# Window attention's low-part score products on 64 rows, in alternating halves of the array

## What was changed

The four products with the keys' high parts stay as they are and come first, one for each head. Behind them come the four products with the keys' low parts, which now read only the 64 rows on which the query's high part lies. That half alternates from head to head, so the stores of the queries put high and low parts on halves by head, and the keys' low part is stored to both halves. The four stores of zeros at the start are gone, and two stores of the keys' low part are added.

```diff
+def query_half(g, c, part):
+    return (g + c + part) % 2
...
             def store_query(c):
...
-                        to = ((1 - g) if part else g) * HEAD
+                        to = query_half(g, c, part) * HEAD
...
             def store_gathered(part):
...
-                    to = ((1 - g) if part else g) * HEAD
                     for c in range(GROUP):
-                        at = g * HEAD + c * ROT
+                        to, at = query_half(g, c, part) * HEAD, g * HEAD + c * ROT
...
             def store_keys():
...
                     sp.dma_start(kl_d[own, g, :], low[own, :]).then_inc(rope_stored, 16)
+                    sp.dma_start(kl_d[other, g, :], low[own, :]).then_inc(rope_stored, 16)
...
-            for g in range(2):
-                for part in range(2):
-                    row = (1 - g) * HEAD + part * HEAD // 2
-                    sp.dma_start(kl_d[row:row + HEAD // 2, g, :], sin[ROT:ROT + HEAD // 2, :]).then_inc(zero_stored, 16)
...
-                    sp.wait_ge(rope_stored, 16 * (6 + 2 * HEADS))
-                    sp.wait_ge(zero_stored, 16 * 4)
+                    sp.wait_ge(rope_stored, 16 * (8 + 2 * HEADS))
...
             def scores(gr):
...
                     pe.matmul(score_bank(gr, h), q_stack[:, g, h, :], kwin_hi[:, g, win_cols(gr)],
                               start=True, stop=False)
-                    pe.matmul(score_bank(gr, h), q_stack[:, g, h, :], kwin_lo[:, g, win_cols(gr)],
+                for h in range(GROUP):
+                    half = query_half(g, h, 0)
+                    rows = slice(half * HEAD, (half + 1) * HEAD)
+                    pe.matmul(score_bank(gr, h), q_stack[rows, g, h, :], kwin_lo[rows, g, win_cols(gr)],
                               start=False, stop=True).then_inc(scored, 1)
...
             def high_query(c):
...
-                    act.wait_ge(rope_stored, 16 * 6)
+                    act.wait_ge(rope_stored, 16 * 8)
```

More of the change, by code:

```diff
@@ L415, in hybrid_layer @@
         raw_stored = [sem(f"raw_stored{j}") for j in range(4)]
-        v_turned, v_made, zero_stored = sem("v_turned"), sem("v_made"), sem("zero_stored")
+        v_turned, v_made = sem("v_turned"), sem("v_made")
         q_landed, kh_landed, kl_landed = sem("q_landed"), sem("kh_landed"), sem("kl_landed")
```

## The program it belongs to

```python
kw = jnp.concatenate([kp[:, :nb], kp[:, 1:nb + 1], kp[:, 2:]], axis=2)   # the block and its neighbours
scores = jnp.einsum('bnqhgd,bnkhd->bnhgqk', qb, kw) * (dh ** -0.5)
scores = jnp.where(valid, scores, -jnp.inf)
m = jnp.maximum(jnp.max(scores, axis=-1, keepdims=True), sink_l)
p = jnp.exp(scores - m)
p = p / (jnp.sum(p, axis=-1, keepdims=True) + jnp.exp(sink_l - m))
out = jnp.einsum('bnhgqk,bnkhd->bnqhgd', p, vw)
```

## Baseline

| what | value |
|---|---|
| time, median of 3 | 919.9 us |
| profiled execution, its time | 919.68 us |
| profiled execution, its span | 917.8 us |
| TensorE, matmuls busy | 904.2 us (99%) |
| VectorE busy | 669.7 us (73%) |
| ScalarE busy | 442.4 us (48%) |
| GpSimd busy | 451.3 us (49%) |
| granted TensorE clock, mean | 0.994 of full speed |
| score matmuls | 128, of which 64 with the keys' low parts |

### Profiler output for the unedited kernel

The page is one execution under the profiler, slowest core; times in us unless marked ns, Lnnn a source line. Parts: engine busy times, 40 slices in busy tenths (PEclk is TensorE's granted clock), DMA queues, the critical chain, the costliest instruction groups (busy, mean ns, idle before and its releaser), DMA issues.

```text
span 917.8 us, 12875 instructions
## 1 busy us (share of the span) xinstructions
PE 904.2 (99%) x4352; PEld 760.9 (83%) x4352; DVE 669.7 (73%) x1081; ACT 442.4 (48%) x866; POOL 451.3 (49%) x304
## 2 busy tenths in 40 slices
PE   9999999999999999999999999999999999999995
PEld 8788888888888888888888888888888888888784
DVE  5697976666666667666584278888896457999887
ACT  7645364444545466545454434343443553444341
POOL 3557744444444444444447644444452645678452
PEclk9999999999999999999999999999999999999998
DMA  8365636353535443734445222222232965740423
GB/s 288 120 151 173 171 131 207 110 173 113 169 115 162 124 122 122 206 126 132 138 161 161 93 81 81 81 81 81 81 92 77 335 231 180 255 151 0 157 97 137
DMA packets 97184, 129.97 MB, mean 142 GB/s; under 512 B 15200, under 2 KB 55008, under 8 KB 97120
## 3 DMA queue, kind: packets, MB, share of 16 engines
q1 hardware_dynamic: 97120, 129.16, 44.5%
HBM read 93.21 MB, written 33.55 MB: 138 GB/s over the span
## 4 chain that ended last, share of the span: by engine, by line
PE 95%; DVE 3%; ACT 1%; issue 1%; DVEq 0%; POOL 0%; ACTq 0%; POOLq 0%
PE pm L978 19%; PE pm L977 19%; PE pm L976 19%; PE pm L1303 3%; PE pm L1302 3%; PE pm L1304 3%; PE sa L1303 2%; PE sa L1302 2%; PE sa L1304 2%; PE pv L1216 2%; PE sa L1106 2%; PE pm L988 1%; PE pm L992 1%; PE pm L989 1%; PE sa L1196 1%; PE pm L1223 1%
## 5 line engine op out<-in xcount | busy, mean ns | idle before, releaser
L869 POOL TENSOR_TENSOR ring<-spots,ring 128x512 fp32r<-128x512 f32 x234 | 335.3, 1435 | 394.6 <-ACT ring L1348 383.0
L976 PE MATMUL pm<-hc_r,ring 128*128 128x512 f32 x784 | 308.3, 393 | 0.0
L978 PE MATMUL pm<-hc_r,ring 128*128 128x512 f32 x784 | 305.8, 390 | 0.0
L977 PE MATMUL pm<-hc_r,ring 128*128 128x512 f32 x784 | 305.7, 390 | 0.0
L1348 ACT ACTIVATE ring<-spots 128x512 fp32r<-128x512 f32 x234 | 146.6, 629 | 283.0 <-PE pm L978 175.5
L978 PEld LDWEIGHTS pm<-hc_r,ring 128*128 128x128 f32 x784 | 147.2, 188 | 30.9
L976 PEld LDWEIGHTS pm<-hc_r,ring 128*128 128x128 f32 x784 | 147.3, 188 | 29.2 <-issue 0.3
L977 PEld LDWEIGHTS pm<-hc_r,ring 128*128 128x128 f32 x784 | 147.4, 188 | 29.0
L1302 PE MATMUL pm<-hc_r,ring 128*128 128x512 f32 x128 | 49.9, 390 | 0.0
L1303 PE MATMUL pm<-hc_r,ring 128*128 128x512 f32 x128 | 49.8, 389 | 0.0
L1304 PE MATMUL pm<-hc_r,ring 128*128 128x512 f32 x128 | 49.8, 389 | 0.0
(11 more groups left out here) (268 smaller groups left out, 1695.5 us busy)
## 6 DMA issues: line engine op xcount, KB each, us to landing
spots<-in_w SPq DMA_DIRECT2D x116, 256.0 KB, 3.3
raw_d<-area SPq DMA_DIRECT2D x72, 256.0 KB, 2.0
area<-raw_d SPq DMA_DIRECT2D x24, 512.0 KB, 3.6
area<-in_x SPq DMA_DIRECT2D x16, 512.0 KB, 4.7
spots<-in_wup SPq DMA_DIRECT2D x24, 256.0 KB, 4.3
spots<-in_wout SPq DMA_DIRECT2D x20, 256.0 KB, 3.8
area_r<-q_d SPq DMA_DIRECT2D x8, 512.0 KB, 4.7
area<-raw_d SPq DMA_DIRECT2D x16, 256.0 KB, 3.5
```

What stands on the lines that cost most here:

```text
L869: nc.gpsimd.tensor_tensor(ring_part(n, 1), operand(n), ring_part(n, 0).bitcast(F32), ALU.subtract).then_inc(lo_made, 1)
L976: pe.matmul(bank, hi, moving_hi(k), start=(k == 0), stop=False)
L977: pe.matmul(bank, hi, moving_lo(k), start=False, stop=False)
L978: mm = pe.matmul(bank, lo, moving_hi(k), start=False, stop=(k == HC - 1))
```

## On the chip

The kernel needs nearly the same time, 0.24% more.

The changed kernel takes 922.27 us (median of 15 runs, 921.19 to 923.54) against 920.0 us before (15 runs, 918.64 to 921.31). The ratio is 1.0024 with a 95% interval of 1.0016 to 1.0033: slower by 2.3 us, about 1.5 to 3.0 us.

The account below looks back on a forecast made before the run. TensorE was taken to bound the kernel. From 920.0 us, 5.2 us saved by paired low products less 2.2 us for passages gave a net gain of 3.0 us: 916.9 us, range 914.3 to 921.0 us.

Parts of the forecast that it names:

- TensorE sets the end: Whole kernel: TensorE has 95% of the chain that ended last, so score-stage savings in its queue count almost in full.
- Low products in opposite halves run side by side: Score stage: neighbouring low products, 10.4 us in total, run in pairs and save half, 5.2 us.
- A passage between full and half rows: Score stage: each of 32 changes between full and half rows costs an estimated 0.07 us, 2.2 us in all.
- the emptied pipeline: Score-stage passages: fully emptying TensorE's pipeline would show up to 0.16 us each time, 5.1 us in all.
- a whole product: Score-stage passages: emptied pipeline plus a visible weight load, some 0.33 us each, 10.6 us in all, giving 925.3 us.
- The two stores more: Before the score stage: two added stores come well ahead of the first scores; no cost was counted for them.
- The softmax has 2.3 us of room: Between last scaling and transposes: 2.3 us of room, so the first head's mask starting some 0.5 us later costs nothing.

## Review

### Why the prediction was wrong

The changed kernel got slower by 2.3 us where 3.0 us of gain were forecast. The main cause is that both costs of the change were set too low. Going from products on 128 rows to products on 64 rows and back, called a passage here, costs 0.19 us each time, 6.0 us in all, and eats the whole gain of the paired products (5.4 us). And two more stores, ahead of the stores of the queries, make TensorE wait once, for 1.3 us.

- *TensorE sets the end.* Right: it stayed busy for 98% of the span, and both losses are time on it. With the low products on half the rows but in one half only, the trace fell 6.0 us behind that of before between the first and the last group of scores, and the kernel took 5.2 us more.
- *Low products in opposite halves run side by side, worth 5.2 us.* Right, in mechanism and size. Between the first and the last group the trace fell 6.0 us behind with all low products of a group in one half, and 0.65 us with neighbours in opposite halves, so the pairs gave back 5.4 us. The Trainium skill ("TensorE: Matmul & The Clock Gate", part 3) states that matmuls in different row groups run concurrently, and these traces agree: the two of a pair start 3 ns apart, and four products took 0.55 us in pairs and 0.88 us one after the other.
- *A passage between full and half rows shows 0.07 us, 2.2 us in all.* This is the step that failed, a term of the sum that was sized without a row. It measured 0.19 us with two passages in a group (0.37 us more on an inner group of four heads) and 0.19 us with eight (1.55 us more); the 32 of the change make 6.0 us. It lay between the two bounds the prediction had worked out, the emptied pipeline (0.16 us) and a whole product (0.33 us), and well above the estimate. The trace splits it in two. The first product behind a passage starts 0.26 us behind the one before it, where 0.17 us is usual. And the next one starts about 0.10 us later than usual again (on the way back 0.34 us behind the first, where 0.23 us is usual). Around an inner group the weight loader stands idle for 0.25 us at each passage, and the load starts only together with its own matmul, which lasts 0.50 us instead of 0.39 on the way back. The Trainium skill ("TensorEngine Tiling (Array Packing)", key properties) states that a change of tiling mode drains TensorE. The traces agree in part: the overlap of the two products at a passage falls from 0.16 us to 0.07 us by their modelled ends, not to nothing, and the late load comes on top.
- *The two stores more come well ahead of the first scores and cost nothing.* Wrong, worth 1.3 us here; the term was put at nothing without a row for it. They are ahead of the scores, but in the same queue ahead of the query stores and gathers, and ScalarE's split of the second query waits for them to land. The gathers and the split came about 3 us later, GpSimd's low parts of the weights 3.7 us later (98.96 against 95.27), and a matmul of the projections waited for them. With the stores changed alone and the matmuls as before the kernel took 921.8 us against 919.93 (1.6 us slower by the ratio) and showed the same wait, of 1.5 us there, and nothing was lost between the first and the last group of scores; with the two added stores moved behind the last query store as copies within DRAM the wait was gone and the time was 920.24 us, while the 0.65 us between those groups stayed. The step looked at who reads the stored rows, not at who stands behind the stores in their queue or waits for them to land.
- *The softmax has 2.3 us of room.* Right: the scaling ends 2.3 us ahead of the transposes after the change as well, and no transpose in that stage waits.

The terms as measured, 6.0 - 5.4 + 1.3 = 1.9 us, give 921.9 us against 922.27 measured, and the interval of the ratio leaves 1.5 to 3.0 us. What stays open is a wait of 0.4 us for GpSimd near 833 us in the profiled execution of the changed kernel, around which this profile falls another 0.95 us behind that of before. The kernel with the two stores moved behind the last query store has it as well and yet takes 920.24 us. The kernels with the stores changed alone, with all low products in one half, and with each low product right behind its high one do not have that wait, though the first of them falls 0.4 us behind there too. Its cause was not looked for, and a part of the 2.3 us may be its.

### What to carry to other kernels

Matmuls on part of the rows are worth it only in runs long enough to pay for the way in and out: here a passage cost 0.19 us, a pair of 384-column products in opposite halves saved about 0.17 us, so two pairs between two passages (0.33 us saved, 0.37 us paid) could not win; a longer run of pairs was not measured. Before adding a DMA that "comes early enough", look at what stands behind it in its queue and how much room that work has, not only at the reader of the data. And a term that no row supports deserves its upper bound in the range, not a value in the middle.

### What the runs showed of the hardware

- A passage between matmuls on 128 rows and on 64 rows costs 0.19 us at the full granted clock, in either direction, and the load behind it starts only with its own matmul.
- Two 64-row products in opposite halves, writing different banks, run together: they start 3 ns apart, and 36 of them were busy for 7.4 us, against 9.5 us with all in one half. A 64-row product alone is no cheaper than one on 128 rows: in one half they stand 0.17 to 0.18 us apart with 384 columns, as the full ones do.
- The granted clock near the end differs between profiles. TensorE waits there for 1.8 us, and in the stretch behind it the clock was 0.89 of full in the profiles of before and after, with matmuls 0.43 us apart for a while (the lower level, 1.2 GHz, as far as that spacing lasts), and 1.00 in that of the kernel with the two added stores moved behind the last query store, after the same wait. The columns are the stretch, its length, busy us (and instructions) of TensorE, its weight loader, VectorE, ScalarE and GpSimd, the granted clock, the DMA share and GB/s; first before:

```profile
865.00:880.00 15.00, 13.21 (x52) 10.38 (x51) 13.32 (x21) 6.92 (x16) 8.44 (x6) 0.89 0.38 141
```

and the kernel with the two stores moved:

```profile
865.00:880.00 15.00, 13.19 (x58) 10.62 (x57) 13.39 (x20) 6.82 (x16) 6.96 (x5) 1.00 0.38 140
```

At the same busy time six matmuls fewer were done. Eight spacings of 0.43 us in place of 0.23 us are worth about 1.6 us, as large as the effects studied here, so single profiles were compared only up to the end of the score stage, ahead of this stretch.
